# K and V of the other tokens by Strassen's seven products, in six blocks of 512 tokens

### Which function is being tuned?

```python
q_a, k_a, v_a, z_a, u_g, v_g, z_g, q_c, z_c, g_logit = jnp.split(x @ w_in, split_at, axis=-1)
y_a = _moba_attention(q_a, k_a, v_a) * silu(z_a)      # 8 heads of 128; blocks of 256 keys, the 3 best past ones by q . mean(k), and the own one
y_g = _spatial_gating(u_g, v_g, w_s, b_s, ...) * silu(z_g)   # uses layer_norm(gelu(v_g))
mem_k, mem_v = mem @ w_mem_k, mem @ w_mem_v           # 256 memory tokens
y_c = _memory_attention(q_c, mem_k, mem_v) * silu(z_c)
merged = sum(sigmoid(g_logit)[b] * (y[b] @ w_branch[b]) for b in range(3))
x = layer_norm(DN_ALPHA * x + merged @ w_out)         # x: (2, 4096, 2048)
```

### What was edited?

K and V of the other tokens are computed in six blocks of 512 tokens. A block has four groups for K (two heads each, 256 moving columns a matmul) and two for V (512 columns); each group is a 2x2 block product in seven products of eight matmuls. ScalarE copies two products out of PSUM, VectorE adds and subtracts, and products 3, 4 and 5 are accumulated on top of banks that have been read in between. VectorE makes the sums of weights once and those of x for every block; the own weights are overwritten by their differences. To make room, the own x and the normalised v are stored to DRAM (xo_scr, vn_scr) before the stage and loaded again behind it, and staging buffers and x buffers move. The memory K and V are placed in groups 7, 10, ... 28 of 36. Selection for head 0 now follows behind the q projection of head 0, after the stage.

```diff
-    xc_d = di("xc", [8, 128, 16, 384])
+    xc_d = di("xc", [6, 128, 16, 512])
...
+    xo_s = nc.dram_tensor("xo_scr", [128, 16, 1024], BF16).ap()
+    vn_s = nc.dram_tensor("vn_scr", [128, 8192], BF16).ap()
...
-        vso = P(40, 64 * VW).rearrange("p (h t d) -> p h t d", h=8, t=8)
-        xc = [P(12 * i, 6144).rearrange("p (k t) -> p k t", k=16) for i in range(2)]
-        kst = [P(32 + 6 * i, 3072).rearrange("p (h t) -> p h t", h=8) for i in range(2)]
-        vst = [P(44 + 6.1875 * i, 24 * VW).rearrange("p (h t d) -> p h t d", h=8, t=3) for i in range(2)]
-        memT = P(24, 4096).rearrange("p (k m) -> p k m", k=16)
+        vso = P(67.5, 64 * VW).rearrange("p (h t d) -> p h t d", h=8, t=8)
+        xc = [R_Y[:, 8192:16384].rearrange("p (k t) -> p k t", k=16), P(24, 8192).rearrange("p (k t) -> p k t", k=16)]
+        xcs = P(40, 6144).rearrange("p (m k t) -> p m k t", m=3, k=8)
+        wks = R_XT[:, 0:12288].rearrange("p (i m k n) -> p i m k n", i=4, m=3, k=8)
+        wvs = P(0, 12288).rearrange("p (m k n) -> p m k n", m=3, k=8)
+        kst = [P(54 + 2 * i, 1024).rearrange("p (h t) -> p h t", h=2) for i in range(2)]
+        vst = P(59.25, 
+32 * VW).rearrange("p (h t d) -> p h t d", h=8, t=4)
...
+            sl = 2 + i % 2 if i < 16 else (i + 2) % 4 if i < 20 else i % 4
...
+        GROUPS = [(0, "v", 0), (0, "v", 1)] + [(0, "k", i) for i in range(4)]
+        for bl in range(1, 6):
+            GROUPS += [(bl, "k", i) for i in range(4)] + [(bl, "v", i) for i in range(2)]
...
+        MEMORY_AT = {7 + 3 * c: c for c in range(8)}
+        LAST_OF = {"k": "22 sum", "v": "22"}
...
+        def same_temps(n):
+            return [p for p in (n - 1, n - 2) if p >= 0 and (p == n - 2 or "v" in (GROUPS[n][1], GROUPS[p][1]))]
...
+            def load_xc(b):
+                h.dma_start(out=xc[b % 2], in_=xc_d[b]).then_inc(l_xc[b % 2].handle, l_xc[b % 2].up(b, by=16))
+            e.wait_ge(st_vn)
+            load_xc(0)
+            for i in range(4):
+                e.wait_ge(st_ko[i], 4 + i)
+            load_xc(1)
...
+            for n in range(34):
+                if n % 6 == 5 and n < 24:
+                    e.wait_ge(pe_s, n, 6)
+                    load_xc(n // 6 + 2)
+                if MEMORY_AT.get(n, 7) < 7:
+                    stream(("mk", MEMORY_AT[n] + 1), ("mv", MEMORY_AT[n] + 1))
+                if n % 2 == 1 and n >= 3:
+                    i = (n - 3) // 2
+                    ks = slice(4 * (i % 4), 4 * (i % 4) + 4)
+                    e.wait_ge(pe_s, n, 6)
+                    h.dma_start(out=wo_d[i // 4][:, ks, :], in_=wo[i // 4][:, ks, :]).then_inc(st_wo[i // 4].handle, st_wo[i // 4].up(by=16))
+            stream(("q", 0), ("zg", 0))
+            e.wait_ge(st_v, 5)
+            stream(("u", 0), ("z", 0))
...
+            e.wait_ge(dve_ln, "vn", 7)
+            h.dma_start(out=vn_s, in_=R_Y[:, 8192:16384]).then_inc(st_vn.handle, st_vn.up(by=16))
+            for i in range(9):
+                e.wait_ge(l_xo[i])
+            for i in range(4):
+                h.dma_start(out=xo_s[:, 4 * i:4 * i + 4, :], in_=xT[:, 4 * i:4 * i + 4, :]).then_inc(st_xo[i].handle, st_xo[i].up(by=16))
...
+            for n, (bl, kind, i) in enumerate(GROUPS):
+                if kind == "k":
+                    e.wait_ge(act_s, n, "22")
...
+                    h.dma_start(out=kT_d[2 * i:2 * i + 2, :, p0:p0 + 512].rearrange("h d t -> d h t"), in_=kst[i % 2]).then_inc(s.handle, s.up(bl, i, by=16))
+                elif i == 1:
+                    e.wait_ge(act_s, n, "12")
+                    e.wait_ge(dve_s, n, "22")
+                    e.wait_ge(dve_c, "vst ones")
+                    n0 = 8 + 4 * bl
+                    h.dma_start(out=v_d[:, :, n0:n0 + 4, :].rearrange("h p n d -> p h n d"), in_=vst).then_inc(st_v.handle, st_v.up(bl, by=16))
+                if (bl, kind, i) == (4, "v", 1):
+                    e.wait_ge(pe_s, n, 6)
+                    h.dma_start(out=R_Y[:, 8192:16384], in_=vn_s).then_inc(l_vn.handle, l_vn.up(by=16))
+                if (bl, kind, i) == (5, "k", 3):
+                    e.wait_ge(pe_proj, "mv", 7, 1)
+                    for j in range(4):
+                        h.dma_start(out=xT[:, 4 * j:4 * j + 4, :], in_=xo_s[:, 4 * j:4 * j + 4, :]).then_inc(l_xr[j].handle, l_xr[j].up(by=16))
+            e.wait_ge(pe_s, 35, 6)
+            for i in range(4):
+                e.wait_ge(st_ko[i], 4 + i)
+            for i in range(2):
+                e.wait_ge(st_k[i], 5, 2 + i)
+            load_kt(0)
+            h.dma_start(out=bsb, in_=bs_d.partition_broadcast(128)).then_inc(l_bs.handle, l_bs.up(by=16))
+            h.dma_start(out=identf, in_=ident_d).then_inc(l_identf.handle, l_identf.up(by=16))
+            store_sel(h, e, 0)
+            for m in range(3):
+                load_mask(0, m)
...
+            e.wait_ge(st_v, 5)
...
+            def kv_product(n, m):
+                bl, kind, g = GROUPS[n]
+                x = xc[bl % 2]
+                bank, w, side = [(0, 4, xcs[:, 0]), (1, 0, xcs[:, 1]), (2, 3, xcs[:, 2]), (1, 1, x[:, 8:16, 256:512]),
+                                 (2, 2, x[:, 0:8, 0:256]), (0, 6, x[:, 8:16, 0:256]), (3, 5, x[:, 0:8, 256:512])][m]
...
+                at = (kind, 0 if kind == "v" else g)
+                if m == 0:
+                    e.wait_ge(l_xc[bl % 2], bl)
+                    e.wait_ge(dve_xc, bl, 0)
+                    e.wait_ge(dve_kw, *at, 4)
+                    banks.take(e, (bank,), ("s", n, "a"), (dve_s, n, "11"))
+                elif m == 1:
+                    e.wait_ge(dve_xc, bl, 1)
+                    banks.take(e, (bank,), ("s", n, "b"), (dve_s, n, "b sum" if kind == "k" else "b-w"))
+                elif m == 2:
+                    e.wait_ge(dve_xc, bl, 2)
+                    banks.take(e, (bank,), ("s", n, "c"), (dve_s, n, "c sum" if kind == "k" else "c+s"))
+                elif m == 3:
+                    e.wait_ge(act_s, n, "s2")
+                    e.wait_ge(dve_kw, *at, 1)
+                elif m == 4:
+                    e.wait_ge(dve_s, n, "w")
+                    e.wait_ge(dve_kw, *at, 2)
+                elif m == 5:
+                    e.wait_ge(act_s, n, "s1")
+                    e.wait_ge(dve_xc, bl, 3)
+                    e.wait_ge(dve_kw, *at, 5)
+                else:
+                    e.wait_ge(dve_xc, bl, 4)
+                    banks.take(e, (bank,), ("s", n, "d"), (dve_s, n, "22"))
+                for kc in range(8):
+                    first, last = kc == 0 and m not in (3, 4, 5), kc == 7
+                    if kind == "v":
+                        rhs = wvs[:, w - 4, kc, :] if w >= 4 else wB[:, w // 2, 8 * (w % 2) + kc, :]
+                        i = h.matmul(PS[bank][:, :], lhsT=side[:, kc, 128 * g:128 * g + 128], rhs=rhs, start=first, stop=last, skip_group_check=m in (3, 4, 5))
+                    else:
+                        lhsT = wks[:, g, w - 4, kc, :] if w >= 4 else wk_sb[2 * g + w // 2][:, 8 * (w % 2) + kc, :]
+                        i = h.matmul(PS[bank][:, 0:256], lhsT=lhsT, rhs=side[:, kc, :], start=first, stop=last, skip_group_check=m in (3, 4, 5))
+                i.then_inc(pe_s.handle, pe_s.up(n, m))
+            for n, (bl, kind, i) in enumerate(GROUPS):
+                if n in MEMORY_AT:
+                    memory_kv(MEMORY_AT[n], 4 * (n % 2) + 2)
+                for m in S_ORDER:
+                    kv_product(n, m)
+                    if n in MEMORY_AT and m == 3:
+                        turn_mv(h, e, MEMORY_AT[n], 4 * (n % 2) + 3)
+            for i in range(4):
+                e.wait_ge(l_xr[i])
+            proj(ALL8, "q", 0, 0)
+            proj(ALL8, "q", 0, 1)
             proj(ALL8, "zg", 0, 0)
+            block_scores(ALL8, 0)
             proj(ALL8, "zg", 0, 1)
             proj(ALL8, "u", 0, 0)
+            transpose_sel(ALL8, 0)
+            e.wait_ge(l_vn)
...
+                h.copy(out=one, in_=ps[0][:, w]).then_inc(act_s.handle, act_s.up(n, "s1"))
+                e.wait_ge(pe_s, n, 1)
+                h.copy(out=two, in_=ps[1][:, w]).then_inc(act_s.handle, act_s.up(n, "s2"))
...
+                    h.copy(out=kst[i % 2][:, 0, 256:512], in_=ps[1][:, w]).then_inc(act_s.handle, act_s.up(n, "21"))
+                    e.wait_ge(pe_s, n, 4)
+                    h.copy(out=kst[i % 2][:, 1, 0:256], in_=ps[2][:, w]).then_inc(act_s.handle, act_s.up(n, "12"))
+                    e.wait_ge(dve_s, n, "11")
+                    h.copy(out=kst[i % 2][:, 0, 0:256], in_=kv_half(t_c, n)).then_inc(act_s.handle, act_s.up(n, "11"))
+                    e.wait_ge(dve_s, n, "22")
+                    h.copy(out=kst[i % 2][:, 1, 256:512], in_=kv_half(t_a, n)).then_inc(act_s.handle, act_s.up(n, "22"))
...
+            def sum_xc(bl, m):
+                x = xc[bl % 2]
+                x11, x12, x21, x22 = x[:, 0:8, 0:256], x[:, 8:16, 0:256], x[:, 0:8, 256:512], x[:, 8:16, 256:512]
```

(186 more changed lines are left out.)

146 lines of the change are left out of this document (42 added, 104 removed).

### What did one profiled run look like?

One profiled execution on the slowest core, in us unless ns is written; L12 is line 12 of the kernel. 1 busy time (PEld: TensorE's weight loads), 2 busy tenths in 40 slices (PEclk: granted clock), 3 DMA queues, 4 the chain that ended last, 5 costly groups with the idle time before them and its releaser, 6 DMA issues.

```text
span 1615.1 us, 24925 instructions; the slowest of 8 cores (1611.8 to 1615.1 us)
## 1 busy us (share of the span) xinstructions
PE 1593.1 (99%) x8904; PEld 810.7 (50%) x8904; DVE 798.3 (49%) x1453; ACT 431.6 (27%) x734; POOL 119.2 (7%) x229
## 2 busy tenths in 40 slices
PE   8999999999999999999999999999999999999997
PEld 4444555555555555555556644444444444444443
DVE  2883111111121155555556444776665565665488
ACT  2210000000100166666666622321111121111000
POOL 3101000000010000000000010011111111110000
PEclk9999999999999999999999999999999999999999
DMA  9997647787886777877666564154555444447822
GB/s 141 181 181 123 127 79 115 114 130 131 125 100 101 151 148 165 165 140 123 153 148 143 83 104 66 31 87 83 92 88 88 82 78 79 79 85 225 277 105 105
DMA packets 77671, 194.63 MB, mean 121 GB/s; under 512 B 9584, under 2 KB 39024, under 8 KB 72048
## 3 DMA queue, kind: packets, MB, share of 16 engines
q0 software_dynamic: 32400, 110.18, 44.4%
q1 hardware_dynamic: 45152, 82.85, 18.8%
HBM read 277.48 MB, written 34.08 MB: 193 GB/s over the span
## 4 chain that ended last, share of the span: by engine, by line
PE 94%; DMA 3%; DVE 1%; issue 1%; POOL 0%; SPq 0%; ACT 0%; DVEq 0%; ACTq 0%; POOLq 0%
PE ps L603 19%; PE ps L809 18%; PE ps L643 10%; PE ps L848 10%; PE ps L658 10%; PE ps L858 6%; PE ps L705 4%; PE ps L683 4%; PE ps L587 3%; PE ps L579 3%; PE ps L651 2%; PE ps L569 1%; PE ps L561 1%; DMA R_MG<-wBvg 1%; DMA R_MG<-v_scr 1%
## 5 line engine op out<-in xcount | busy, mean ns | idle before, releaser
L603 PE MATMUL ps<-R_XT,R_P 128*128 128x512 bf16 x1536 | 386.2, 379 | 0.6 <-ACT R_P L908 0.6
L603 PEld LDWEIGHTS ps<-R_XT,R_P 128*128 128x128 bf16 x1536 | 147.2, 98 | 140.3 <-issue 0.8
L965 ACT ACTIVATE R_P<-ps 128x512 bf16<-128x512 f32 (+2 forms) x320 | 169.0, 558 | 30.8 <-PE ps L683 22.6
L809 PE MATMUL ps<-R_XT,R_P 128*128 128x512 bf16 x768 | 169.8, 379 | 0.1
L658 PE MATMUL ps<-R_MG,R_P 128*128 128x512 bf16 x768 | 168.1, 379 | 0.0
L643 PE MATMUL ps<-R_P,R_Y 128*128 128x384 bf16 x1024 | 167.7, 326 | 0.0
L848 PE MATMUL ps<-R_Y,R_P 128*128 128x512 bf16 x736 | 162.6, 379 | 0.0
L643 PEld LDWEIGHTS ps<-R_P,R_Y 128*128 128x128 bf16 x1024 | 100.2, 98 | 67.1
L1264 DVE TENSOR_TENSOR R_P<-R_P 128x512 bf16<-128x512 bf16 (+2 forms) x336 | 113.8, 371 | 32.0 <-ACT R_P L965 25.6
L809 PE MATMUL ps<-R_P 128*128 128x512 bf16 x576 | 128.6, 379 | 0.4 <-ACT R_MG L908 0.4
L809 PEld LDWEIGHTS ps<-R_XT,R_P 128*128 128x128 bf16 x768 | 75.1, 98 | 90.9 <-issue 0.6
(11 more groups left out here) (152 smaller groups left out, 1564.1 us busy)
## 6 DMA issues: line engine op xcount, KB each, us to landing
R_P<-wA POOLq DMA_DIRECT2D x96, 512.0 KB, 8.1
R_P<-xc POOLq DMA_DIRECT2D x8, 1536.0 KB, 15.3
R_P<-wbr POOLq DMA_DIRECT2D x46, 256.0 KB, 5.0
R_MG<-v_scr SPq DMA_DIRECT2D x8, 1056.0 KB, 18.4
wo_scr<-wo POOLq DMA_DIRECT2D x16, 512.0 KB, 25.1
R_MG<-kT_scr SPq DMA_DIRECT2D x8, 1024.0 KB, 20.6
v_scr<-R_P SPq DMA_DIRECT2D x16, 396.0 KB, 10.2
kT_scr<-R_P SPq DMA_DIRECT2D x8, 768.0 KB, 14.0
```

The lines of the kernel that those rows point to most:

```text
L603: i = h.matmul(PS[bank_of[name]][:, :], lhsT=ws[sl][:, kc, :], rhs=xT[:, kc, half * 512:(half + 1) * 512], start=kc == 0, stop=kc == 15)
L809: i = h.matmul(PS[bank][:, :], lhsT=gw[n % 2][:, w, kc, :], rhs=moving[:, kc, :], start=kc == 0 and m not in (3, 4, 5), stop=kc == 7, skip ...
L965: h.activation(out=pT[k % NP][:, 0:w], in_=PS[banks.of("s", hd, ui)][:, 0:w], func=AF.Exp, scale=SCALE_A).then_inc(act_exp.handle, act_exp ...
```

### How long did it take before?

| | |
|---|---|
| median of 3 runs | 1618.28 us (1617.77 to 1618.98) |
| the profiled execution, its own time | 1616.66 us |
| its span, first to last instruction, slowest core | 1615.1 us (cores 1611.8 to 1615.1) |
| granted TensorE clock, mean | 0.995 to 0.997 |
| busy: PE, PEld, DVE, ACT, POOL | 1593.1, 810.7, 798.3, 431.6, 119.2 us |
| chain that ended last | PE 94%, DMA 3%, DVE 1%, issue 1% |
| DMA busy share in the stage, 195 to 550 us | 0.72, 112 GB/s |

### What was predicted before the run?

The prediction took TensorE to bound the kernel: 1618.3 us, less 40 saved by the products, plus 13 of waits (entry, block ends, x for block 0, K buffers, exit), gives 1591 us, expected between 1581 and 1605.

### Did it help?

The kernel now needs 2.8% more time.

The changed kernel takes 1667.1 us (median; undisturbed runs 1663.6 to 1667.1), against 1618.3 before: the ratio is 1.0277 (1.0254 to 1.0299), 49 us slower where 27 us less were forecast. Runs in which one die was held at a lower clock are left out of every ratio here. The profiled execution has a span of 1665.6 us on its slowest core.

A forecast was written before the change was run, and what follows sets the result against it.

The forecast's parts named there:

- TensorE bounds the stage, so fewer columns shorten it: Whole kernel: TensorE busy in 99% of the span, so fewer columns shorten the time unless a wait replaces them.
- The products save 40 us: K and V of the other tokens: seven products for eight save 35 to 42 us, taken as 40.
- the two K staging buffers cost 2 us: K stores: buffers reused about 9 us after a store is issued, 256 KB took 9.0 us; 2 us of waits.
- Entry 2 us: Stage entry: VectorE's sums, about 8 us, precede release of product 4, which TensorE wants after 7 us; 2 us.
- Block ends 2 us: Five block ends: two x sums of 1.2 us stand ahead of a release; 2 us in all.
- x for block 0 late, 2 us: Before the stage: block 0's x load waits for the spill of v, DMA engines full up to entry; 2 us.
- Exit 5 us: Stage exit: u weights wait for the last V store; with the reload of x and late masks, 5 us.
- The stated way to a slower result: K groups: crowded transfers hold ScalarE and VectorE 1.5 us in most of 24, entry/exit 8 us more; about 1622 us; slower 0.04.

The follow-up runs named there:

- the kernel with no stalls: Changed kernel with x loads in four pieces, output-weight copies moved to attention heads 3 to 6, and x blocks 2 to 5 not loaded: 1647.8 us, ratio 1.0181.

### Why was the prediction wrong?

The main cause of the 49 us lies in the stage that was changed, K and V of the other tokens. Five times the store of a K pair, 256 KB, lands late, 14.7 to 29.3 us after its issue, while its staging buffer is wanted again after 7 to 13 us. TensorE stood still for 54.4 us in the five stalls behind it, and had its granted clock at 0.50, the 1.2 GHz level, after them. Sending the x block of the next tokens in four pieces of 512 KB, with the same buffers and the same bytes, brought the time from 1667.1 to 1617.2 us, which is the time before the change and not the forecast of 1591.

- **TensorE bounds the stage, so fewer columns shorten it.** True before the change. After it stores bound the stage in five places.
- **The products save 40 us.** With the x loads and the output weights out of the way, the stage less its idle time took 325.7 us against 361.2 before: 35.5 us saved, the low end of the 35 to 42 forecast.
- **The step that failed: the two K staging buffers cost 2 us, since 256 KB took 9.0 us to land.** That was the median of the stores of the own K, before the stage, and after the change the median was still 8.8. The size that counts is the longest landing, at the moments where the new schedule sends most: at a block's end 2 MB of x, 1 MB of V, two copies of output weights, two of memory weights and two more K stores shared the queues with it, 5.9 MB in 40 us. The term should have been 54.4 us of idle time, with about 11.9 us for the lower clock (337.6 us of stage without its idle time, against 325.7 in the kernel with no stalls). A third and fourth K buffer in the first three of six blocks took 22 us off the time.
- **Entry 2 us.** It was 1.75 us where forecast, behind VectorE's weight sums ahead of product 4, and 0.8 us more at the first K pair, behind the sums of its weights.
- **Block ends 2 us.** The x sums of VectorE held TensorE up at the first block end alone, for 2.8 us; at the other four, behind a V group, they cost nothing, so the size came out near by luck. In TensorE's timeline:

```profile
238.70 1.03 PE L728 MATMUL ps<-R_P,R_Y 128*128 128x256 bf16 x8 [1.46 <-ACT otmp L1017]
241.12 1.87 PE L728 MATMUL ps<-R_P,R_Y 128*128 128x256 bf16 x8 [1.38 <-DVE otmp L1338]
```

  The three sums of 3.5 us in all, from 232.0 us, stand ahead of the results that ScalarE needs before it can copy again, and the other two, to 240.6 us, ahead of the sum that releases product 4. Waits that I had not seen came on top, in groups with a memory tile, where a product wants the PSUM bank that VectorE is still emptying of the turned memory V: four of 0.86 us in the kernels without late K stores, and 0.6 us in the V groups.
- **x for block 0 late, 2 us.** It was in time; the spill of x took 43 us to land and held TensorE up nowhere. All the small waits of the stage came to 9.4 us in the kernel without late stores, against 6 forecast for these three terms.
- **Exit 5 us.** The rest behind the stage grew by 9.8 us: TensorE waited 2.7 us for the weights of u and 8.3 us for the q weights of the second head, which arrive among masks, K and V of the first. The second wait I had not seen.
- **The stated way to a slower result** was the right one, crowded transfers that hold ScalarE and VectorE, and had chance 0.04. It gave 1622 us, from 1.5 us in each of 24 groups, where it is 5 to 15 us in five of them, plus the clock.

In sum the stage came out 71.5 us over its forecast (400.7 against 361.2 - 40 + 8 = 329.2) and the rest 4.8 us over.

Sharing and order both matter. With the V store put behind two K stores and x whole, the time was 1628.0 us, and the three K stores that used to stand right behind it landed in 17 to 19 us in place of 27 to 29. With x in pieces and the V store still ahead they landed in 10 to 11 us. With the V store moved and x in pieces together it was 1658.4: the V store then took 32.8 us and held its own staging buffer, 40.2 us of idle time. Without the copies of the output weights the stage came to 340.9 us, but they cost 26.1 us in attention. The stage is therefore not short of bytes on average (DMA share 0.62 from 182 to 500 us, and 0.69 with x in pieces, against 0.73 before), but of slack: with four K buffers the V buffer and the memory weights held TensorE up, with x in pieces the memory weights, with the V store moved as well its own buffer, and with the output weights moved the masks.

What stays open: how the 5.9 MB would have to be ordered so that neither store is late; that was not tried. Nor do sharing and order add up to a sum of two parts: taking the V store away took 9 to 13 us off a landing, cutting x 17 to 19 us, and the last stall, with no x load beside it, went with the V store's place alone, but also with the output weights moved out of the stage.

### What carries over to other kernels?

Before you cost a reused staging buffer, write down everything that is in the queues when its store is issued, and take the longest landing under such a load, not the median. A stall on TensorE can cost more than its length: behind the stops of 5 to 15 us here the granted clock was halved for some microseconds. When seven products take the place of eight, the time they free is only had if each buffer has slack for the burst at a block's end; cut large loads in pieces first, and look at which other buffer the delay moves to.

### What did the runs show of the hardware?

The granted clock was 1.00 up to the stop of TensorE at 330 us, 0.50 from 335 us on, and back to 0.97 in the window from 350 us, about 5 us after work began again. In this profile the mean clock of the eight cores was 0.973 to 0.981, against 0.995 to 0.997 before.

Of two cores with neighbouring numbers (0 and 1, 2 and 3, 4 and 5, 6 and 7) one was 9.1 to 28.3 us slower than the other in all 28 pairs of the seven new profiles, where before the change no such pair differed by more than 3.2 us. With the x pieces:

```profile
core 0: 1613.3 us, clock 0.990
core 1: 1597.7 us, clock 0.994
core 2: 1596.8 us, clock 0.993
core 3: 1615.9 us, clock 0.988
```

Which of the two loses changes from kernel to kernel, and between executions of one: of cores 0 and 1 of the changed kernel, core 0 was slower in two of the three undisturbed runs and core 1 in the third. Cores 2 and 3 here differ in what they waited for: 12.1 against 21.7 us of ScalarE for K stores, 0.5 against 7.5 us of TensorE for the memory weights. By the Trainium skill, "HBM Reference", section "Specifications (TRN2)", the two cores of a domain share its bandwidth. That would fit the pairs; no run here left one of a pair idle, so the cause isn't shown.
